# Output projection of prompt tiles 0 to 4 moved from its own stage into the mixer steps

## What was changed

The output projection of prompt tiles 0 to 4 is done in mixer steps 3 to 7, for tile s-3 in step s. The weights come as eight strips of 128 columns (512 KB each, laid out contiguously as an extra input) into two buffers; the attention output is used from SBUF as it is transposed, now in slot 0, and the other mixer outputs are loaded back. A tile has four bursts of two strips: three in slot 0, one in slot 1. Each burst's 256 columns are copied by ScalarE to one of two buffers and added by a DMA to the rows of x in the scratch. The late stage projects the sample tile and tiles 5, 6, 7 and normalises all nine in a new order. The arena in SBUF is 3072 columns longer, and the ring of GpSimd's dynamic DMA is given 4096 bytes.

```diff
-OUT_ORDER = (0, NT) + tuple(range(1, NT))
+EARLY = 5
+BURSTS = ((0, 1, 2), (3,), ())
+LATE = (NT, 5, 6, 7)
+NORM_ORDER = (0, 2, NT, 1, 5, 3, 6, 4, 7)
...
+def projects(s):
+
+    return s - 3 if 0 <= s - 3 < EARLY else None
+
+
+def order_covers(tiles):
+
+    return max(NORM_ORDER.index(t) for t in tiles) + 1
 
...
+        wq, yac, part = zone(AHEAD0, ARENA, wq=(2, 8, P), yac=(4, P), part=(2, 256))
...
+        def part_n(l, a, q):
+
+            return (l * EARLY + a) * 4 + q
+
+        def strip_n(l, a, k):
+
+            return (l * EARLY + a) * 8 + k
...
-                for t in range(1, TILES):
+                def load_x(t):
                     sp.wait_ge(s_full_a, A_AT[l, t - 1, "x1"] + 1)
                     sp.dma_start(xb[:rows(t), :], x_src(l, t)).then_inc(s_x, 16)
+
+                def load_strip(a, k):
+
+                    n = strip_n(l, a, k)
+                    if n >= 2:
+                        l2, a2, k2 = (n - 2) // (8 * EARLY), (n - 2) // 8 % EARLY, (n - 2) % 8
+                        if k2 % 2:
+                            sp.wait_ge(s_full_a, A_AT[l2, a2, f"op{k2 // 2}"] + 1)
+                        else:
+                            sp.wait_ge(s_even, (n - 2) // 2 + 1)
+                    sp.dma_start(wq[:, n % 2, :, :], D["w_out_strips"][l, k]).then_inc(s_wq[n % 2], 16)
+
+                def load_outputs(a):
+
+                    if a or l:
+                        sp.wait_ge(s_full_a, A_AT[(l, a - 1, "op3") if a else (l - 1, EARLY - 1, "op3")] + 1)
+                    sp.wait_ge(s_yst, T(l, a) + 1)
+                    for i, c in enumerate((0, 6)):
+                        sp.dma_start(yac[:, 2 * i:2 * i + 2, :], y_scr[a].rearrange("p (c r) -> p c r", c=8)[:, c:c + 2, :]).then_inc(s_yac, 16)
+                load_x(1)
+                for s in range(TILES - 1):
+                    if projects(s) is not None:
+                        for k in range(2, 8):
+                            load_strip(projects(s), k)
+                    if s + 2 < TILES:
+                        load_x(s + 2)
+                    if l == 0 and s == 1:
+                        sp.dma_start(x_scr[0:EARLY * P, :], D["x_prompt"].rearrange("a t d -> (a t) d")[0:EARLY * P, :]).then_inc(s_xcp, 16)
+                    if projects(s + 1) is not None:
+                        for k in range(2):
+                            load_strip(projects(s + 1), k)
+                        load_outputs(projects(s + 1))
...
-                for t in OUT_ORDER:
-                    R = rows(t)
-                    if 2 <= t < NT:
-                        sp.wait_ge(s_full_d, D_AT[l, t - 2, "r1"] + 1)
+                for t in (0, NT, 2, 5, 1, 3, 6, 4, 7):
+                    R = rows(t)
+                    if t == 7:
+                        sp.wait_ge(s_full_d, D_AT[l, 5, "r1"] + 1)
                         sp.dma_start(yTl[:, t % 2, :, :], y_scr[t].rearrange("p (c r) -> p c r", c=8)).then_inc(s_y[t % 2], 16)
                     if t == 1:
 
                         sp.wait_ge(s_full_d, D_AT[l, NT, "r1"] + 1)
-                    sp.dma_start(xall[:R, t, :], x_src(l, t)).then_inc(s_xr[t], 16)
+                    if t == 0:
+                        for i in range(2):
+                            sp.wait_ge(s_acc[i], 16 * part_n(l + 1, 0, 0) // 2)
+                    sp.dma_start(xall[:R, t, :], x_scr[t * P:(t + 1) * P, :] if t < EARLY else x_src(l, t)).then_inc(s_xr[t], 16)
                     if t == 0:
                         sp.dma_start(gml, D["norm_mlp"][l].partition_broadcast(P)).then_inc(s_gml, 16)
-                    if t == 1:
+                    if t == 5:
                         load_up(0)
...
+                def add_part(a, q):
+
+                    if l == 0 and a == 0 and q == 0:
+                        pool.wait_ge(s_xcp, 16)
+                    pool.wait_ge(s_evac, A_AT[l, a, f"op{q}"] + 1)
+                    pool.dma_start(x_scr[a * P:(a + 1) * P, 256 * q:256 * q + 256], part[:, q % 2, :], accum_op=ALU.add).then_inc(s_acc[q % 2], 16)
...
+                    if projects(s) is not None:
+                        for q in range(2):
+                            add_part(projects(s), q)
...
-                    if attends(s - 1) is not None:
+                    if attends(s - 1) is not None and attends(s - 1) >= EARLY:
                         a = attends(s - 1)
                         pool.wait_ge(s_evac, A_AT[l, a, "yb"] + 1)
                         store(y_part(a, 2, 4), yB)
...
+                        if projects(s) is not None:
+                            add_part(projects(s), 2)
+                            add_part(projects(s), 3)
...
+                def part_out(a, q):
+
+                    n = part_n(l, a, q)
+                    if n >= 2:
+                        act.wait_ge(s_acc[q % 2], 16 * (n // 2))
+                    b = take((l, a, f"op{q}"))
+                    copy(part[:, q % 2, :], b[:, 0:256]).then_inc(s_evac, 1)
+
...
+                def project_out(a, q):
+
+                    if q == 0:
+                        pe.wait_ge(s_yac, 32 * (l * EARLY + a + 1))
+                    b = a_bank((l, a, f"op{q}"))
+                    for i in range(2):
+                        n = strip_n(l, a, 2 * q + i)
+                        pe.wait_ge(s_wq[n % 2], 16 * (n // 2 + 1))
+                        for m, c in enumerate((0, 1, 6, 7, 2, 3, 4, 5)):
+                            if q == 0 and i == 0 and m == 4:
+                                evac((l, a, "yb"))
+                            y = yB[:, c - 2, :] if 2 <= c < 6 else yac[:, c if c < 2 else c - 4, :]
+                            ins = mm(b[:, P * i:P * i + P], y, wq[:, n % 2, c, :], start=m == 0, stop=m == 7)
+                        ins.then_inc(s_full_a if i else s_even, 1)
+
                 for i in range(8):
                     project(0, i)
                 for s in range(NST):
                     P_, A_, N_ = s < TILES, attends(s), s + 1 < TILES
                     for h in range(9):
+                        if h == 0 and attends(s - 1) is not None:
+                            attention_T(attends(s - 1))
                         if h == 1:
-                            if attends(s - 1) is not None:
-                                attention_T(attends(s - 1))
                             if P_:
                                 heads_T(s)
                         if h == 2:
@@ -1270,8 +1381,14 @@
                             probs_T(A_, h - 1)
                         if h < 7 and A_ is not None:
                             logits(A_, h + 1)
+                        if h == 0 and projects(s) is not None:
+                            for q in BURSTS[0]:
+                                project_out(projects(s), q)
                         if h >= 1 and A_ is not None:
                             values(A_, h - 1)
+                        if h in (1, 2) and projects(s) is not None:
+                            for q in BURSTS[h]:
+                                project_out(projects(s), q)
...
-                for at, t in enumerate(OUT_ORDER):
-                    R = rows(t)
-                    if t < NT:
-                        pe.wait_ge(s_y[t % 2], 16 * (l * NT // 2 + t // 2 + 1))
-                    else:
-                        evac((l, "s", "ot3"))
-                    for n in range(2):
-                        b = d_bank((l, t, f"r{n}"))
-                        for c in range(8):
-                            ins = mm(b[:R, :], yTl[:, t % 2, c, :] if t < NT else yTs[:, c, :], wout[:, c, 512 * n:512 * n + 512], start=c == 0, stop=c == 7)
-                        ins.then_inc(s_full_d, 1)
-                    if at:
-                        norm_t(at - 1)
+                for k in range(2 * len(LATE)):
+                    t, n = LATE[k // 2], k % 2
+                    R = rows(t)
+                    if n == 0:
+                        if t == NT:
+                            evac((l, "s", "ot3"))
+                        elif t == 6:
+                            pe.wait_ge(s_y[0], 16 * (l + 1))
+                        else:
+                            pe.wait_ge(s_y[1], 16 * (2 * l + (t - 5) // 2 + 1))
+                    b = d_bank((l, t, f"r{n}"))
+                    for c in range(8):
+                        ins = mm(b[:R, :], yTl[:, t % 2, c, :] if t < NT else yTs[:, c, :], wout[:, c, 512 * n:512 * n + 512], start=c == 0, stop=c == 7)
+                    ins.then_inc(s_full_d, 1)
+                    norm_t(k)
 
...
-                for at in range(TILES + 1):
-                    if at < TILES:
-                        t = OUT_ORDER[at]
-                        R = rows(t)
-                        for n in range(2):
-                            b = take((l, t, f"r{n}"))
-                            v.wait_ge(s_xr[t], 16 * (l + 1))
-                            x = xall[:R, t, 512 * n:512 * n + 512]
-                            tt(x, x, b[:R, :], ALU.add).then_inc(s_took, 1)
```

(80 more changed lines are left out.)

## The program it belongs to

```python
(a_gate, a_x, b_q, b_k, b_v, b_qi, b_ki, b_wi, c_q, c_k, c_v, c_g, c_a) = split_cols(xn @ w_in)
...
x = x + jnp.concatenate([y_a, y_b, y_c], axis=-1) @ w_out
hid = rmsnorm(x, norm_mlp) @ w_up
x = x + jnp.square(jax.nn.relu(hid)) @ w_down
```

## Where the time went without the edit

| what | value |
|---|---|
| time, median of 3 runs | 4066.44 us (4061.01 to 4068.26) |
| span of the profiled execution | 4072.7 us |
| TensorE (PE) busy | 3569.3 us, 88% |
| VectorE (DVE) busy | 2124.8 us, 52% |
| ScalarE (ACT) busy | 1018.2 us, 25% |
| GpSimd (POOL) busy | 474.9 us, 12% |
| DMA | 229.61 MB, mean 56 GB/s |
| PE share of the chain that ended last | 74% |
| TensorE waits for L1536 before the head transposes, 250 to 700 us | 59.7 us in 5 times |

### Profiler output for the unedited kernel

One profiled execution on the slowest core, in us unless ns is written; L12 is line 12 of the kernel. 1 busy time (PEld: TensorE's weight loads), 2 busy tenths in 40 slices (PEclk: granted clock), 3 DMA queues, 4 the chain that ended last, 5 costly groups with the idle time before them and its releaser, 6 DMA issues.

```text
span 4072.7 us, 52249 instructions
## 1 busy us (share of the span) xinstructions
PE 3569.3 (88%) x17850; PEld 2698.7 (66%) x17850; DVE 2124.8 (52%) x4881; ACT 1018.2 (25%) x2269; POOL 474.9 (12%) x637
## 2 busy tenths in 40 slices
PE   5778778888799999999987787787787999999999
PEld 3545555556447999999855554555464489999997
DVE  1347778877523444434323577887773334343344
ACT  2232333233401111111123233333234011111110
POOL 0100000221301000000001000002122000000000
PEclk9888888775999999999998888876768999999999
DMA  4000000237621111111410000002465201111111
GB/s 137 15 21 14 14 11 9 46 56 140 208 80 52 42 42 42 54 51 42 140 46 22 14 14 14 11 14 60 41 173 183 88 32 57 48 42 42 42 42 55
DMA packets 189759, 229.61 MB, mean 56 GB/s; under 512 B 72723, under 2 KB 150613, under 8 KB 189493
## 3 DMA queue, kind: packets, MB, share of 16 engines
q1 hardware_dynamic: 161796, 165.17, 15.1%
q0 software_dynamic: 20416, 50.27, 3.9%
q10 hardware_dynamic: 7280, 10.83, 0.8%
HBM read 203.22 MB, written 22.98 MB: 56 GB/s over the span
## 4 chain that ended last, share of the span: by engine, by line
PE 74%; DVE 10%; issue 5%; ACT 5%; DVEq 2%; SPq 1%; DMA 1%; POOLq 1%; POOL 1%; ACTq 0%
PE bank L1389 13%; PE bank L1390 13%; PE bank L1391 13%; PE bank L1096 10%; PE bank L1382 6%; PE bank L1092 5%; PE bank L1194 4%; DVE arena L1454 2%; ACT arena L709 2%; PE bank L1178 2%; DVE arena L1721 1%; PE bank L1186 1%; PE bank L1307 1%; PE bank L1140 1%; SPq L464 1%
## 5 line engine op out<-in xcount | busy, mean ns | idle before, releaser
L1861 DVE TENSOR_TENSOR x_rows<-x_rows,bank 128x512 f32<-128x512 f32 (+1 forms) x576 | 396.1, 688 | 632.1 <-PE bank L1391 632.1
L1096 PE MATMUL bank<-arena 128*128 128x512 f32 (+5 forms) x1440 | 526.5, 521 | 3.0 <-ACT arena L737 1.5
L1454 DVE TENSOR_SCALAR_CACHE_REDUCE arena<-arena,vectors 128x384 bf16<-128x384 f32 (+7 forms) x434 | 500.0, 1152 | 47.5 <-POOLq L406 15.3
L709 ACT ACTIVATE arena<-bank 128x512 f32<-128x512 f32 (+11 forms) x848 | 325.1, 440 | 772.3 <-PE bank L1096 334.0
L1389 PE MATMUL bank<-xT_hi,w_up_hi 128*128 128x364 f32 (+1 forms) x1536 | 506.0, 329 | 5.3 <-DVE vectors L1842 5.3
L1391 PE MATMUL bank<-xT_hi,w_up_lo 128*128 128x364 f32 (+1 forms) x1536 | 506.0, 329 | 0.0
L1390 PE MATMUL bank<-xT_lo,w_up_hi 128*128 128x364 f32 (+1 forms) x1536 | 505.9, 329 | 0.0
L1389 PE MATMUL bank<-w_down_hi,hidden_hi 128*128 128x512 f32 x1152 | 449.5, 390 | 7.5 <-issue 7.5
L1390 PE MATMUL bank<-w_down_lo,hidden_hi 128*128 128x512 f32 x1152 | 449.6, 390 | 0.0
L1391 PE MATMUL bank<-w_down_hi,hidden_lo 128*128 128x512 f32 x1152 | 449.6, 390 | 0.0
L1096 PEld LDWEIGHTS bank<-arena 128*128 128x128 f32 (+1 forms) x1440 | 254.5, 194 | 254.8 <-issue 226.4
(11 more groups left out here) (251 smaller groups left out, 4369.4 us busy)
## 6 DMA issues: line engine op xcount, KB each, us to landing
w_up_landing<-in_w_up SPq DMA_DIRECT2D x32, 1024.0 KB, 7.3
w_down_landing<-in_w_down SPq DMA_DIRECT2D x32, 1024.0 KB, 4.9
arena<-in_cache_k SPq DMA_DIRECT2D x160, 128.0 KB, 2.7
arena<-in_cache_v SPq DMA_DIRECT2D x160, 128.0 KB, 2.6
arena<-in_cache_v POOLq DMA_DIRECT2D x96, 128.0 KB, 3.1
arena<-in_cache_k POOLq DMA_DIRECT2D x96, 128.0 KB, 2.9
arena<-in_w_in ACTq DMA_DIRECT2D x4, 2048.0 KB, 16.1
out_projection<-in_w_out SPq DMA_DIRECT2D x16, 512.0 KB, 9.7
```

Of the source, the lines that this page charges most:

```text
L709: return act.activation(dst, src, ACT.Copy, scale=scale)
L1096: ins = mm(b[:R, o:o + w], xnT[:, c, 0:R], w_in[:, c, c0:c0 + w], start=c == 0, stop=c == 7)
L1454: ts(junk, sc, cf[:R].bitcast(F32), None, ALU.is_ge, ALU.add, accum_out=cnt[:R])
L1861: tt(x, x, b[P - R:P, :], ALU.add).then_inc(s_took, 1)
```

## Expected

The prediction took the output-projection stage as bound by TensorE, which idles in the mixer steps waiting for VectorE. It summed 4066 - 136 + 30 = 3960 us and forecast 3962 us, range 3925 to 4010 us.

## Measured

New time over old: 0.9712, so faster.

The kernel took 3946.9 us (median of 4 runs, 3943.07 to 3957.44), the kernel before beside it 4067.4 us: the ratio is 0.9712, with a 95% interval of 0.9696 to 0.9729. It is 120 us faster, 15 us better than forecast, and inside the range. The profiled execution spans 3948.1 us. One execution told of further down, of the kernel after without some small stores, ran at a granted clock of 0.60 and took 5448 us; it is left out of the medians and ratios.

A forecast was written before the change was run, and what follows sets the result against it.

The forecast's parts named there:

- 136 us for the late stage: Output-projection stage: five tiles leave it, 70 us per layer, of which 68 us are gained, 136 us in all.
- three bursts of 11.1 us: Mixer steps, slot 0: three bursts of early projection, 11.1 us, set against TensorE's 12.29 us idle before the head transposes.
- 30 us net: Mixer steps: some 7 us added per step less half of 8 us from the clock, 3 us for ten steps each.
- The clock giving back half of 8 us: Mixer steps, 20 us after the idle stretch: filling it may keep TensorE's clock higher, counted as half of 8 us.
- 3.7 us per step for the burst in slot 1: Mixer steps, slot 1: the one burst there adds its full 3.7 us to each step.
- 3 us per step past the idle time: Mixer steps, slot 0: strips landing in 3.6 us, the sixth ending near 14.6, put work about 3 us past idle time.
- The slower outcome that the prediction named: Mixer steps: strips landing only in 9.7 us lose about 18 us per step, giving 4110 us; chance of slower 0.03.
- The adds through memory: Mixer steps: residual adds through memory, holding the two partial-sum buffers, would slow the kernel the same way; no separate size.

## Afterwards

### Why the prediction was right, and where its steps missed

**The main cause.** Moving the output projection of five tiles out of the late stage shortened that stage from 134 to 64 us in each layer, 139.5 us in all, because it was and is bound by TensorE (64.49 of 64.70 us busy); the mixer steps grew by 14.2 us, and the kernel went from 4067.4 to 3946.9 us. With the early work left out and the DMA ring at its old size, the kernel took 3925.4 us against 4070.2 beside it, 145 us less: that is what the shorter late stage is worth, with some 5 us from the mixer steps, where that kernel's attention transposes come earlier and five stores per layer are gone (which of these brings the 5 us was not tried). The prediction said 136 us for the late stage, from 14 us a tile and the transposes that stay.

**The early work fits into idle time; its price comes with the loads of its weights.** The prediction said that TensorE's 12.3 us of idle time in slot 0, ahead of the head transposes, would take up three bursts of 11.1 us. Shown: with only two strips loaded per tile and used by all bursts, so that no burst waits, and the stores of the sample rows' convolution state left out, the kernel took 3924.1 us, and the three bursts (96 matmul instructions) took 10.98 us. From step 2 to step 8 of the two layers it needed 591.3 and 589.0 us, the kernel without any early work 590.0 and 589.0. With all eight strips loaded as in the change, and those stores left out too, it took 3947.7 us: some 25 us for ten steps. In steps 3 to 7 of layer 0 TensorE waited 18.4 us for strips and the steps were 16.2 us longer, so the waits are the likely cause; a slowing of other work by the transfers themselves was not tried apart.

**The steps that missed.** The prediction charged 3 us per step for bursts that reach past the idle time, 3.7 us for the burst in slot 1, and took back 4 us per step through the clock: 30 us net (its sum gives 3960 us, and it forecast 3962). The net is near the measured 25 us of the loads; between the traces of before and after the mixer steps grew by 14 us. But the terms are not:

- *The clock giving back half of 8 us*: it gave nothing. 48 useless matmuls (10.98 us) in the idle time of the kernel before raised the granted clock of the next 20 us from 0.50 to 0.71 (of 2.4 GHz, so part of the stretch left the 1.2 GHz level) and cut TensorE's busy time there from 15.82 to 10.50 us, and the kernel took 4067.8 us against 4068.2. What was gained became waiting, most of it for ScalarE in one place (5.39 us against 1.27). The Trainium skill, in "TensorE: Matmul & The Clock Gate", section "HAM oscillation — how this bites in real kernels", tells of the engine falling to half clock over and over when it waits for its data, and counts the lost half of the throttled time as wall time. This trace agrees on the fall (0.50 behind an idle stretch of 12.29 us), but not on the price: here the rest did not wait for TensorE, and the time lost to the lower clock was no time of the kernel.
- *3.7 us per step for the burst in slot 1*: no such price shows. With all four bursts and no waits for strips, step 2 to step 8 took 1.3 us longer than with no bursts in layer 0 and the same in layer 1.
- *3 us per step past the idle time*: too small a delay and too direct a price. A strip landed in 4.3 us and not in 3.6, and in the step read for the prediction slot 0's bursts took 17.1 us and not 14.6, 4.8 us past the old idle time. On average 2.5 us per step reached the end. Two thirds of that shows in VectorE's waits in layer 0: 6.1 us for GpSimd's roots and 5.0 us for ScalarE, waits that are gone or down to 0.9 us without the strip waits. The likely path is the fixed order of these two engines, which stand behind the bursts; the last third was not traced.

So a charge of 37 us for the burst in slot 1 and a credit of 40 us for the clock, neither of which shows in the runs, all but cancelled. That the net came close is luck, and it left the forecast 15 us from the 3946.9 us measured.

**The slower outcome that the prediction named** needed strips that land in 9.7 us. They took 3.2 to 7.8 us, median 4.3. The adds through memory, which it feared likewise, landed in 3.9 us (median), and ScalarE shows no wait for them in steps 3 to 7 of layer 0.

### What to carry to other kernels

Work that fits the idle time of an engine is free only if its data is there too: with two buffers for the six strips of a step's first three bursts, loading them cost about 25 us of a possible 145. Count a restored clock as time only where the rest waits for TensorE in that very stretch; a faster engine that then waits longer has gained nothing. And when removing a cost changes nothing in total, compare the traces stage by stage before calling it absorbed: another limit may have closed in right behind it.

### What the runs showed that was not expected

The smaller ring of GpSimd's dynamic DMA is a limit of its own. In the kernel without the early work and with 4096 bytes, sixteen stores of 1.5 KB, written element by element, were issued five, then seven, then four at a time, with 18.64 and 28.55 us of standstill between; with the old size eight took 5.95 to 6.15 us without a gap. That kernel took 3939.0 us with the small ring (0.9678) and 3925.4 us with the old one (0.9650), and the kernel with strips loaded once went from 3944.8 to 3924.1 us when these stores left.
